# Third expert pair's gate-up weights requested before the first row gather

**Profiler page.** The page is one execution under the profiler, slowest core; times in us unless marked ns, Lnnn a source line. Parts: engine busy times, 40 slices in busy tenths (PEclk is TensorE's granted clock), DMA queues, the critical chain, the costliest instruction groups (busy, mean ns, idle before and its releaser), DMA issues. The chain is left out here.

```text
span 1465.4 us, 19419 instructions
## 1 busy us (share of the span) xinstructions
PE 1346.7 (92%) x7097; PEld 968.5 (66%) x7097; DVE 695.8 (47%) x1415; ACT 257.8 (18%) x554; POOL 146.3 (10%) x278
## 2 busy tenths in 40 slices
PE   5999999999999999999989998999999898888784
PEld 2787667788787787676767776788878632222233
DVE  1434677555667675310105566775567611111125
ACT  2201112112222531110112121510001300000001
POOL 0223100000000000222210003000001211111111
PEclk7899999999999999999999997899999888999995
DMA  9463223313313323555561110512236499999945
GB/s 361 155 137 94 98 73 124 121 58 116 115 58 121 103 60 127 180 170 189 187 217 60 41 30 30 219 58 72 86 107 271 187 375 427 424 424 423 409 161 183
DMA packets 61440, 250.87 MB, mean 171 GB/s; under 512 B 10058, under 2 KB 19690, under 8 KB 52234
## 3 DMA queue, kind: packets, MB, share of 16 engines
q1 hardware_dynamic: 40978, 184.26, 34.3%
q10 hardware_dynamic: 10264, 44.97, 8.6%
q0 software_dynamic: 10112, 20.47, 4.1%
HBM read 234.47 MB, written 22.91 MB: 176 GB/s over the span
## 5 line engine op out<-in xcount | busy, mean ns | idle before, releaser
L350 PE MATMUL psum<-arena 128*128 128x272 f32 x1792 | 423.3, 394 | 1.0 <-DVE arena L1903 1.0
L350 PEld LDWEIGHTS psum<-arena 128*128 128x128 f32 x1792 | 339.0, 190 | 80.9 <-issue 6.7
L362 PE MATMUL psum<-arena 128*128 128x272 f32 x1064 | 249.3, 393 | 2.2 <-DVE arena L2078 1.9
L362 PEld LDWEIGHTS psum<-arena 128*128 128x128 f32 x1064 | 199.8, 189 | 51.7 <-issue 9.7
L1255 PE MATMUL psum<-arena 128*128 128x272 f32 x512 | 122.8, 397 | 0.0
L2541 PE MATMUL psum<-arena 128*64 128x512 f32 x512 | 115.6, 603 | 2.7 <-DVE arena L2640 2.7
L1255 PEld LDWEIGHTS psum<-arena 128*128 128x128 f32 x512 | 96.2, 190 | 25.9 <-DVE arena L1380 3.6
L2541 PEld LDWEIGHTS psum<-arena 128*64 128x64 f32 x512 | 35.9, 136 | 71.2 <-issue 71.2
L2562 PE MATMUL psum<-arena 128*64 128x512 f32 x256 | 69.8, 694 | 1.2 <-DVE arena L2629 1.2
L1380 DVE TENSOR_TENSOR arena<-arena,psum 128x272 f32<-128x272 f32 x16 | 7.0, 439 | 132.1 <-ACT arena L1332 123.9
L1574 PE MATMUL psum<-arena 128*128 128x272 f32 x256 | 64.8, 407 | 2.9 <-PEq L206 2.9
(11 more groups left out here) (374 smaller groups left out, 1433.4 us busy)
## 6 DMA issues: line engine op xcount, KB each, us to landing
arena<-in_weights SPq DMA_DIRECT2D x153, 512.0 KB, 4.3
arena<-in_w_gu SPq DMA_DIRECT2D x32, 2048.0 KB, 17.6
arena<-in_w_down ACTq DMA_DIRECT2D x28, 1024.0 KB, 17.2
arena<-in_weights ACTq DMA_DIRECT2D x16, 512.0 KB, 4.1
arena<-in_pages_k POOLq DMA_DIRECT2D x40, 128.0 KB, 3.3
arena<-in_x SPq DMA_DIRECT2D x2, 2176.0 KB, 13.8
arena<-in_pages_v SPq DMA_DIRECT2D x32, 128.0 KB, 3.0
arena<-in_pages_v POOLq DMA_DIRECT2D x32, 128.0 KB, 3.3
```

Source lines behind the costliest of these rows:

```text
L350: mm = pe.matmul(out[:, h, :], lhsT=w_of(n, c), rhs=act[:, c, h * HALF:(h + 1) * HALF], start=(c == 0), stop=(c == DC - 1))
L362: mm = pe.matmul(out, lhsT=w[:, c * P:c * P + P], rhs=x[:, c, :], start=(c == 0), stop=(c == 3))
```

**Old kernel.**

| | before |
|---|---|
| median of 3 runs | 1465.02 us |
| profiled execution's own time | 1467.18 us |
| its span | 1465.4 us |
| TensorE (matmul) busy | 1346.7 us, 92% |
| VectorE busy | 695.8 us, 47% |
| DMA, mean over the span | 171 GB/s |
| gate-up transfers | 32 of 2,048 KB, 17.6 us median from issue to landing |
| down transfers on ScalarE's queue | 28 of 1,024 KB, 17.2 us |

**Computes.**

```python
def hier_moe(h, wg, we, w_gate, w_up, w_down):
    ...
    top_p, top_i = lax.top_k(pf, TOP_K_EXPERTS)
    wts = pg_sel[..., None] * top_p / jnp.sum(top_p, axis=-1, keepdims=True)
    ...
    gate = jnp.einsum('bld,edf->blef', h, w_gate)
    up = jnp.einsum('bld,edf->blef', h, w_up)
    act = jax.nn.silu(gate) * up * combine[..., None]
    return jnp.einsum('blef,efd->bld', act, w_down)
```

**Modification.** The third pair's gate-up weights (pair 2) are asked for in two halves. The first expert's request waits until all five blocks of rows are turned, the second's until all row writes have landed. The wait for the first gather is gone, and later pairs follow as before.

```diff
-                def gate_up_in(r, p):
+                def gate_up_in(r, p, experts=(0, 1)):
 
                     sp.wait_ge(s_gu, r * NP + (p if p >= GU else (2, 1, 1)[p]))
-                    for e in range(2):
+                    for e in experts:
                         sp.dma_start(w_gu[p % GU][e], ins["w_gu"][2 * p + e]).then_inc(wgu_full[p % GU], 16)
...
                     gate_up_in(r, 1)
+                    sp.wait_ge(s_row_ps, NR)
+                    gate_up_in(r, 2, (0,))
+                    for k, n in enumerate((2, 1, 1, 1)):
+                        sp.wait_ge(s_h2w[k], 16 * n)
+                    gate_up_in(r, 2, (1,))
                     sp.wait_ge(s_slot, 1)
                     sp.reg_load(trips, rounds_i[0:1, 0:1])
-                    sp.wait_ge(gath[0], r * (8 * NP) + 16)
-                    for p in range(2, NP):
+                    for p in range(3, NP):
                         gate_up_in(r, p)
```

**Forecast.** The prediction took DMA to set the pace in the expert stage, its saturated stream waiting for the first gate-up product. It summed 1465.0 - 0 (transfer) + 3 (gather delay) = 1468 us, 8 times in 10 between 1461 and 1474.

**Outcome.** The kernel now needs 0.71% more time.

The changed kernel takes 1476.84 us, the median of 20 runs, against 1466.11 us for 20 runs of the kernel before. The ratio is 1.0071, with a 95% interval of 1.0056 to 1.0086: by that ratio it is slower by 10.4 us (8.2 to 12.6). One run of the 20, 1790.66 us at a clock of 0.73, was disturbed and is left out of the ratio; the others lie between 1471.16 and 1483.87 us. The forecast of 1468 us, 1461 to 1474, was too low. The profiled execution took 1475.25 us, its span is 1473.6 us, 8.2 longer than before.

What follows compares the result with a forecast made beforehand.

Steps and rivals of the forecast that it cites:

- the 9.9 us of transfer: Third pair's weights, 4.2 MB at 424 GB/s, moved into the hole before the saturated stream; claimed gain 0.
- the saturated stream: Expert stage, between 1220 and 1300 us: queues move 424 GB/s at a DMA share of 1.01.
- a delay of the gather is passed on whole to the first product and the stream: First gather in the expert stage: its 2 to 5 us delay reaches the first gate-up and the saturated stream undiminished.
- I estimate 2 to 5 us of delay: First gather, slowed by the third pair's weights flowing beside it and the last row writes; entered the sum as 3 us.
- both crowdings: Third pair's first half beside the last row writes, second half beside the first gather; together 2 to 5 us.
- the hole: Ahead of the saturated stream: queues at 163 GB/s between 1160 and 1170 us and 287 in the next ten.
- the second gather might come sooner: Expert stage: possible partial gain, unsized, if early weights landed before the gather starts and were no longer beside the second gather.

**Why the forecast had the side right and the size wrong.**

**The main cause.** The first gather of rows became late, and the whole expert stage starts from it. 2,048 KB of weights were put beside the last two row writes, which it must wait for, and 2,048 KB beside the gather itself. In the traces, counted from the request for the second pair's weights, which is here called the start of the stage, the gather is issued 5.0 us later, its rows come 3.9 us later after that, and the first gate-up product runs 0.4 us longer (9.64 against 9.24), together 9.2 us at the product's end. The timed loss is 10.4 us (8.2 to 12.6). With the same requests at the same places, but 128 KB in each instead of 2,048, the kernel took as long as before (ratio 0.9999, 0.9979 to 1.0018).

**That the 9.9 us of transfer (4.2 MB at 424 GB/s) would not come back: right.** The forecast said that the fourth pair's weights wait for the first product to free a buffer, so that loading the third pair earlier does not start the saturated stream earlier. With the third pair's transfers cut to a sixteenth at their old place, the kernel took 1467.77 us against 1467.28 (ratio 1.0007, 0.9985 to 1.0029), where it would have taken 1457 if these bytes counted in full. In all six traces (the kernel before, the changed one and four experiments) the last scatter follows the end of the first product by 239.6 to 240.5 us, while that end itself moves by 9.2 us. The product's end sets the time of the stage.

**That a delay of the gather is passed on whole to the first product and the stream: right.** Counted from the start of the stage, the gather's rows came 8.8 us later, the product's end 9.2, and the constant 240 us behind it shows the rest. The page of the profile would not: the chain of waits that it gives for the kernel before, followed back from the end, reaches only to 1425 us, the end of the stage.

**"I estimate 2 to 5 us of delay": this term failed, and it is why the time lay outside the range.** It measured 9.2 us in the traces. The forecast named both crowdings, of the row writes and of the gather, and gave one figure for the two, with no sum behind it. They stand in series: the gather waits for the writes, and the second half of the weights was released by the same event as the gather, so it flowed just when the gather's rows should. With the first half alone moved, the product ended 5.6 us late (timed 7.8 us, 4.3 to 11.1). With the second half alone moved it ended 2.9 us late (timed 2.3 us, -0.4 to 5.3), and the wait for the gather's rows grew by 2.1 us against 3.9 in the change. A likely reason, not tested by itself, is that it was released there 3.0 us ahead of the gather's issue, which still waited for the table; in the change the last write, landed at 1170.9 us, released it only 1.2 us ahead of the gather's issue.

**The row writes were not priced, and the hole was read too wide.** The forecast took the 163 GB/s between 1160 and 1170 us for a hole. Read in two parts, the kernel before shows that the first 4 us of it are nearly full, with the row writes that the gather waits for (span and length, busy us of PE, PEld, DVE, ACT and POOL, then clock, DMA share, GB/s):

```profile
1160.00:1164.00 4.00, 2.41 (x16) 1.80 (x14) 2.93 (x11) 2.89 (x3) 0.00 (x0) 0.96 0.94 375
1164.00:1170.00 6.00, 3.71 (x58) 3.46 (x60) 2.83 (x17) 2.12 (x4) 1.26 (x1) 0.50 0.08 23
```

The first half was requested when the rows were turned, at 1158.97 us in the changed kernel (1160.4 us in the times of the kernel before, which is 1.5 us behind), so it went beside these writes and not into the empty part. The last write had 1.9 us of slack before the change (landed at 1165.7 us, the table of slots ready at 1167.6). Counted from the start of the stage it landed 6.7 us later, so the slack took up 1.9 and about 5 came through. As an estimate, 2.1 MB at the stream's 424 GB/s are 4.9 us; a delay of that size for the writes could have been had from the rows.

**That the second gather might come sooner, once the early weights had landed: it didn't.** They had not landed; their second half was requested only when the writes were through, at 1170.9 us. The first two gathers took 7.7 us in the median from issue to landing, against 4.2 before.

The Trainium skill, "DMA: Bandwidth & Descriptors", section "Issuing engines are not separate DMA queues", states that transfers started by different engines run on the same 16 DMA engines and interleave. The traces agree: writes issued by ScalarE's queue went from 4.0 and 2.8 us to 11.0 and 9.6 us when SyncE's queue carried weights.

**What to carry to other kernels.**

An empty stretch of the DMA queues is worth filling only if the transfers behind it would start sooner for it; find what frees the next buffer, and test the worth of the hole by cutting the transfer's bytes and keeping its waits. Read the stretch in short pieces first: a mean over 10 us can hide that its first part is full. If the stretch holds the small transfers that the next stage starts from (here row writes and the gather that reads them), a bulk transfer put there can cost its full time (5.6 us here for one of 4.9, 2.9 for one released well ahead of the gather), and two such crowdings in series add up. Release bulk loads by the landing of the critical transfer, as the kernel before did.

**What the runs showed of the hardware.**

That small writes lose nearly all of the DMA engines to a large read for a time was not expected. From 1162 to 1164 us the queues of the changed kernel stood so (packets, MB, share of 16 engines; q1 carries the weights, q10 the row writes):

```profile
q1 hardware_dynamic: 42, 0.69, 97.7%
q10 hardware_dynamic: 9, 0.03, 3.5%
```

In the kernel before, the same 2 us had 196 packets of row writes and 0.69 MB in them:

```profile
q10 hardware_dynamic: 196, 0.69, 89.1%
```

In the next 2 us of the changed kernel, from 1164 to 1166, the two queues moved about as many packets as each other, and from 1166 to 1168 it was 43 of weights to 59 of row writes:

```profile
q1 hardware_dynamic: 29, 0.48, 83.1%
q10 hardware_dynamic: 24, 0.10, 11.9%
```

The weight packets are of 16 KB (0.48 MB / 29), the row packets of 4 KB (0.10 MB / 24). Worked out from these lines, over 16 engines and 2 us, a weight packet held an engine for about 0.9 us and a row packet for 0.16. So with turns about even by packet the writes get about an eighth of the engines' time: the small packets lost to the large ones here, though by count of packets neither queue was preferred.

The first gather shows the first stretch again: issued at 1172.14 us beside the second half of the weights, its queue had moved 6 packets by 1177 us, in the window from 1175 to 1177 us of the changed kernel (q0 carries the gather):

```profile
q1 hardware_dynamic: 49, 0.80, 94.0%
q0 software_dynamic: 6, 0.02, 3.0%
```

The Trainium skill, "DMA: Bandwidth & Descriptors", section "Queues, rings and completion order", states that each DMA engine goes round the queues that have work and turns at the end of a packet, which is several descriptors there. The sums over the 16 engines agree with even turns from 1164 to 1168 us (29 to 24, then 43 to 59). They do not from 1162 to 1164 us (42 to 9) nor at the gather's beginning (49 to 6), where the weights went nearly alone; whether the packets that the profile counts are those of the page, and why these transfers begin with such a stretch, stays open.

TensorE's clock: the first product started at a granted clock of 0.50, the level of 1.2 GHz, in the changed kernel as in the one before. It took 9.64 against 9.24 us, and 10.04 with the second half alone moved, where the second product of both kernels, at a clock of 1.00, takes 7.09. The difference goes with the moment at which the clock rose, and not with the length of TensorE's wait for the gather's rows. The mean granted clock was 0.80 from 1180 to 1182 us in the kernel before, 0.77 from 1188 to 1190 in the changed one and 0.52 from 1184 to 1186 with the second half alone. Worked out from these, the rise came 4.4, 5.2 and 6.0 us after the product's start, while the wait had been 1.3, 10.1 and 3.4 us. What sets that moment is not shown here. Between the two kernels the product's time differs by 0.4 us, a small part of the loss.
